# Norm roots in groups, a bias round trip on another queue, and a row scale on GpSimd in a two-layer decoder trunk

### What does this kernel compute?

```python
for l in range(DEPTH):                      # 2 layers
    h = rms_norm(x, norm_pre[l]);  u = h @ w_in[l]
    oa = diff_attention(a_q, a_k, a_v, lam, rel_bias)      # first mixer: 4 heads, two score maps each
    oa = rms_norm(oa, da_subln[l]) * (1 - lam_init)        # the row scale
    ob = mla_attention(q_nope, q_rope, k_nope, k_rope, v)  # second mixer: 8 heads
    oc = sliding_window_attention(c_q, c_k, c_v, sinks[l], rel_bias)  # third
    y = (g0 * ((oa * silu(a_z)) @ w_br_a[l]) + g1 * ((ob * silu(b_z)) @ w_br_b[l])
         + g2 * ((oc * silu(c_z)) @ w_br_c[l]))
    x = x + rms_norm(y @ w_out[l], norm_post[l])
    x = x + sigmoid(x @ w_ple_gate[l]) * (p[l] @ w_ple_proj[l])
# rms_norm: y * rsqrt(mean(y*y) + EPS) * w
```

### What was edited?

In the setup ScalarE's queue, no longer SyncE's, writes the bias row to HBM and loads it back, ahead of the squares. The roots are taken on GpSimd in four groups of four tiles, each when its squares are there, and the first weight loads are issued behind the second group. VectorE alternates: four bias tables, then four normed tiles, three times, then the last four tiles; there are four tile buffers in place of two, each with a semaphore of its own. In the first mixer the whole row-scale chain runs on GpSimd within `a_u`, as plain two-operand steps; `a_scale` is gone. On TensorE the product of an older job comes behind the last score piece of a job, not behind the first. The eight projections `bz 0` move from the last `a` head to the front of the first `b` head, whose units are placed in the first half of its jobs.

```diff
     ("a", 2): [("lat", t) for t in range(16)] + four("aq", 3) + four("ak", 3) + four("kv"),
-    ("a", 3): four("bq", 0) + four("bk", 0) + four("bv", 0) + eight("bz", 0),
-    ("b", 0): four("bq", 1) + four("bk", 1),
+    ("a", 3): four("bq", 0) + four("bk", 0) + four("bv", 0),
+    ("b", 0): eight("bz", 0) + four("bq", 1) + four("bk", 1),
     ("b", 1): four("bq", 2) + four("bk", 2) + four("bv", 1) + eight("bz", 1)[:4],
...
             total = total * 0.9
+        if hk == ("b", 0):
+            total = total * 0.5
         done = 0
...
                     scores(n, p)
-                if p == 0:
+                if p == np_ - 1:
                     for j in DUE.get(n, []):
...
             if s in (3, 11) and hd > 0:
-                act.wait_ge(s_nw.h, s_nw.at("rows", l, hd - 1, half))
                 act.wait_ge(s_ua.h, s_ua.at(l, hd - 1, half))
...
         act.activation(out=ang, in_=ang, func=AF.Sin, scale=-0.5, bias=halfpi[:, 0:1]).then_inc(s_seta.h, s_seta.mark("s2"))
+
+        act.wait_ge(s_setv.h, s_setv.at("tv"))
+        act.dma_start(out=scr_d.ap(), in_=tvec[0:12, :]).then_inc(s_scr.h, s_scr.mark("t", by=16))
+        act.wait_ge(s_scr.h, s_scr.at("t"))
+        act.dma_start(out=Thk, in_=AP(scr_d, 0, [[1, 128], [383, 12], [1, 256]])).then_inc(s_scr.h, s_scr.mark("thk", by=16))
         for t in range(NT):
...
-        def a_scale(n):
-
-            st, hd, s = JOBS[n]
-            half = s // 8
-            dve.wait_ge(s_O.h, s_O.at(l, n // 4))
-            dve.wait_ge(s_nw.h, s_nw.n)
-            if hd > 0:
-                dve.wait_ge(s_ua.h, s_ua.at(l, hd - 1, half))
-            dd = d0[:, hd % 2, 8 * half:8 * half + 8]
-            dve.scalar_tensor_tensor(out=nc_[:, 0:8], in0=dd, scalar=EPS, in1=dd, op0=ALU.mult, op1=ALU.mult).then_inc(s_nw.h, s_nw.mark())
-            dve.wait_ge(s_nw.h, s_nw.n)
-            dve.scalar_tensor_tensor(out=nv[:, 0:8], in0=sqA[:, 8 * half:8 * half + 8], scalar=1.0 / 128.0, in1=nc_[:, 0:8], op0=ALU.mult, op1=ALU.add
-                                     ).then_inc(s_nw.h, s_nw.mark("rows", l, hd, half))
-            rsqrt_steps(dve, s_nw, rsA[:, 8 * half:8 * half + 8], 8, 0, s_ra, l, hd, half)
-
         def bc_scale(n):
...
                 merge(n - 1)
-            for j in DUE.get(n - 2, []):
-                if JOBS[j][0] == "a" and j % 8 == 7:
-                    a_scale(j)
             for j in DUE.get(n - 1, []):
...
         dve.tensor_copy(out=tvec[0:12, :], in_=PS(0, 383)[0:12, :]).then_inc(s_setv.h, s_setv.mark("tv"))
-
-        dve.wait_ge(s_sq.h, s_sq.at("x", NT - 1))
-        dve.tensor_scalar(out=nv[:, 0:16], in0=stat[:, 0:16], scalar1=1.0 / D_, scalar2=EPS, op0=ALU.mult, op1=ALU.add).then_inc(s_nw.h, s_nw.mark())
-        rsqrt_steps(dve, s_nw, stat[:, 16:32], 16, 0, s_nw)
-        dve.wait_ge(s_row.h, s_row.at("gpre0"))
-        for t in range(NT):
-            if t >= 2:
-                dve.wait_ge(s_hT[t % 2].h, s_hT[t % 2].at(0, t - 2))
-            dve.scalar_tensor_tensor(out=hn0[t % 2], in0=xall[t], scalar=stat[:, 16 + t:17 + t], in1=gpre0,
-                                     op0=ALU.mult, op1=ALU.mult).then_inc(s_hn.h, s_hn.mark(0, t))
-
-        for hd in range(12):
+        def tables(hd):
+
             c = tb0[hd % 2]
...
             dve.tensor_tensor(out=lo, in0=c, in1=hi, op=ALU.subtract).then_inc(s_bc.h, s_bc.mark(hd, "lo"))
+
+
+        for g in range(4):
+            for hd in range(4 * g, min(4 * g + 4, 12)):
+                tables(hd)
+            if g == 0:
+                dve.wait_ge(s_row.h, s_row.at("gpre0"))
+            dve.wait_ge(s_r0.h, s_r0.at(g))
+            for t in range(4 * g, 4 * g + 4):
+                if t >= 4:
+                    dve.wait_ge(s_h0[t % 4].h, s_h0[t % 4].at(t - 4))
+                dve.scalar_tensor_tensor(out=hn0[t % 4], in0=xall[t], scalar=stat[:, 16 + t:17 + t], in1=gpre0,
+                                         op0=ALU.mult, op1=ALU.mult).then_inc(s_hn.h, s_hn.mark(0, t))
         dve.tensor_copy(out=maskB, in_=maskAC[:, 0, 128:256])
...
+
+    def pool_rsqrt(pool, y, n, done, *key):
+
+        v = pv[:, 0:n]; c = pc[:, 0:n]
+
+        def step(ins):
+            ins.then_inc(s_ps.h, s_ps.mark())
+            pool.wait_ge(s_ps.h, s_ps.n)
+
+        step(pool.tensor_scalar(out=y.bitcast(I32), in0=v.bitcast(I32), scalar1=-0.5, scalar2=float(0x5f3759df), op0=ALU.mult, op1=ALU.add))
+        step(pool.tensor_scalar(out=v, in0=v, scalar1=-0.5, scalar2=None, op0=ALU.mult))
+        for it in range(3):
+            step(pool.tensor_tensor(out=c, in0=y, in1=y, op=ALU.mult))
+            step(pool.tensor_tensor(out=c, in0=c, in1=v, op=ALU.mult))
+            step(pool.tensor_scalar(out=c, in0=c, scalar1=1.5, scalar2=None, op0=ALU.add))
+            ins = pool.tensor_tensor(out=y, in0=c, in1=y, op=ALU.mult)
+            if it < 2:
+                step(ins)
+        ins.then_inc(done.h, done.mark(*key))
...
             half = s // 8
-            pool.wait_ge(s_ra.h, s_ra.at(l, hd, half))
+            pool.wait_ge(s_O.h, s_O.at(l, n // 4))
+            pool.wait_ge(s_ua.h, s_ua.n)
+            dd = d0[:, hd % 2, 8 * half:8 * half + 8]
+            pool.tensor_tensor(out=pc[:, 0:8], in0=dd, in1=dd, op=ALU.mult).then_inc(s_ps.h, s_ps.mark())
+            pool.tensor_scalar(out=pv[:, 0:8], in0=sqA[:, 8 * half:8 * half + 8], scalar1=1.0 / 128.0, scalar2=None, op0=ALU.mult
+                               ).then_inc(s_ps.h, s_ps.mark())
+            pool.wait_ge(s_ps.h, s_ps.n)
+            pool.tensor_scalar(out=pc[:, 0:8], in0=pc[:, 0:8], scalar1=EPS, scalar2=None, op0=ALU.mult).then_inc(s_ps.h, s_ps.mark())
+            pool.wait_ge(s_ps.h, s_ps.n)
+            pool.tensor_tensor(out=pv[:, 0:8], in0=pv[:, 0:8], in1=pc[:, 0:8], op=ALU.add).then_inc(s_ps.h, s_ps.mark())
+            pool.wait_ge(s_ps.h, s_ps.n)
+            pool_rsqrt(pool, rsA[:, 8 * half:8 * half + 8], 8, s_ra, l, hd, half)
+            pool.wait_ge(s_ra.h, s_ra.n)
             o = Ocp[half].rearrange("p (k e) c -> p k e c", e=2)
...
     def pool_program(pool):
-        first_loads(pool, 0)
+        for g in range(4):
+            pool.wait_ge(s_sq.h, s_sq.at("x", 4 * g + 3))
+            pool.wait_ge(s_r0.h, s_r0.n)
+            pool.tensor_scalar(out=pv[:, 0:4], in0=stat[:, 4 * g:4 * g + 4], scalar1=1.0 / D_, scalar2=EPS, op0=ALU.mult, op1=ALU.add
+                               ).then_inc(s_ps.h, s_ps.mark())
+            pool.wait_ge(s_ps.h, s_ps.n)
+            pool_rsqrt(pool, stat[:, 16 + 4 * g:20 + 4 * g], 4, s_r0, g)
+            if g == 1:
+                first_loads(pool, 0)
         stage_end(pool, "pool")
...
                          ).then_inc(s_xl[t // 4].h, s_xl[t // 4].mark("first", t // 4, by=16))
-        sp.wait_ge(s_setv.h, s_setv.at("tv"))
-        sp.dma_start(out=scr_d.ap(), in_=tvec[0:12, :]).then_inc(s_scr.h, s_scr.mark("t", by=16))
-        sp.wait_ge(s_scr.h, s_scr.at("t"))
-        sp.dma_start(out=Thk, in_=AP(scr_d, 0, [[1, 128], [383, 12], [1, 256]])).then_inc(s_scr.h, s_scr.mark("thk", by=16))
         for t in range(NT):
             sp.wait_ge(s_hn.h, s_hn.at(0, t))
-            sp.dma_start_transpose(out=hT[:, :, t * 128:(t + 1) * 128], in_=hn0[t % 2]).then_inc(s_hT[t % 2].h, s_hT[t % 2].mark(0, t, by=16))
+            sp.dma_start_transpose(out=hT[:, :, t * 128:(t + 1) * 128], in_=hn0[t % 4]).then_inc(s_h0[t % 4].h, s_h0[t % 4].mark(t, by=16))
         sp.wait_ge(s_bc.h, s_bc.at(11, "lo"))
         sp.dma_start(out=bc_d.ap(), in_=bC0.rearrange("p a b c -> p (a b c)")).then_inc(s_bcd.h, s_bcd.mark(by=16))
-        stage_end(sp, "sp", s_bcd, s_hT[0], s_hT[1])
+        stage_end(sp, "sp", s_bcd, *s_h0)
```

More of the change, by code:

```diff
@@ L238, in emit @@
     s_hT = [sem("dma_normed_transposed_%d" % i) for i in range(2)]
+    s_h0 = [sem("dma_first_normed_transposed_%d" % i) for i in range(4)]
+    s_r0 = sem("first_row_scales")
+    s_ps = sem("pool_scale_step")
     s_bm = sem("bias_matmul")
@@ L331, in emit @@
     rt = f32(4, 64)
+    pv = stat[:, 44:52]
+    pc = stat[:, 52:60]
     sqj = b16(384)
@@ L347, in emit @@
     Jsb = f32(128); maskAC = f32(2, 256)
+    hn0 += [b16(D_), b16(D_)]
     top[0] = M0
```

### Where does the old version spend its time?

How to read it: one execution, slowest core, us unless ns; L and a number is a source line. 1 busy time by engine, 2 the same in 40 slices (tenths; PEclk the granted TensorE clock), 3 DMA queues, 4 the chain that set the end, 5 groups by cost and what they waited for, 6 DMA issues and landing times.

```text
span 2798.5 us, 47789 instructions; the slowest of 8 cores (2754.4 to 2798.5 us)
## 1 busy us (share of the span) xinstructions
PE 2216.8 (79%) x13908; PEld 1099.4 (39%) x14026; DVE 1566.6 (56%) x3302; ACT 1355.4 (48%) x2974; POOL 1039.5 (37%) x1574
## 2 busy tenths in 40 slices
PE   0388878867778979998987887878676798899998
PEld 0134434344446334443332434334353553344443
DVE  1447777877774552223562678677777556322255
ACT  2045556557775642222342555646677666222233
POOL 0005333364445014553561515234452530355343
PEclk9989889578898989998778887876788899899999
DMA  9523324439997974662853243342999788565345
GB/s 201 91 31 54 69 52 69 85 63 154 174 157 122 164 119 36 79 72 72 179 153 49 38 71 61 63 71 61 144 158 172 128 124 150 76 68 69 48 143 151
DMA packets 827576, 282.68 MB, mean 101 GB/s; under 512 B 782220, under 2 KB 811320, under 8 KB 826936
## 3 DMA queue, kind: packets, MB, share of 16 engines
q1 hardware_dynamic: 686648, 230.44, 41.3%
q0 software_dynamic: 140672, 49.16, 17.1%
HBM read 137.81 MB, written 25.18 MB: 58 GB/s over the span
## 4 chain that ended last, share of the span: by engine, by line
PE 52%; DVE 12%; issue 11%; DMA 9%; SPq 8%; POOL 4%; ACT 3%; DVEq 1%; POOLq 0%; ACTq 0%
PE ps L535 12%; DMA arena<-arena 7%; PE ps L542 6%; PE ps L609 5%; SPq L1496 5%; PE ps L699 5%; PE ps L622 4%; PE ps L581 4%; PE ps L554 4%; DVE arena L1007 3%; DVE arena L1026 3%; PE ps L703 2%; PE ps L615 2%; PE ps L678 2%; ACT arena L840 1%
## 5 line engine op out<-in xcount | busy, mean ns | idle before, releaser
L699 PE MATMUL ps<-arena 96*128 96x512 bf16 (+7 forms) x1280 | 431.5, 406 | 225.0 <-DVE arena L1007 214.5
L1007 DVE TENSOR_SCALAR_CACHE_REDUCE arena<-ps 128x1024 f32<-128x1024 f32 (+7 forms) x512 | 495.8, 989 | 200.5 <-PE ps L703 91.4
L850 ACT ACTIVATE arena<-arena 128x1152 f32<-128x1152 f32 (+15 forms) x256 | 306.1, 1201 | 150.7 <-DVE arena L1007 149.9
L535 PE MATMUL ps<-arena 128*128 128x512 bf16 x1504 | 362.9, 381 | 17.0 <-SPq L507 15.4
L856 ACT ACTIVATE arena<-arena 128x1152 bf16<-128x1152 f32 (+15 forms) x256 | 306.3, 1198 | 130.6 <-DMA arena<-arena 77.2
L1187 DVE SCALAR_TENSOR_TENSOR arena<-arena,ps 128x512 f32<-128x512 f32 x192 | 132.1, 688 | 384.2 <-ACT arena L910 382.0
L1007 DVE TENSOR_SCALAR_CACHE_REDUCE arena<-ps,arena 128x128 f32<-128x128 f32 (+7 forms) x256 | 208.6, 817 | 211.9 <-PE ps L706 115.8
L910 ACT ACTIVATE arena<-ps 128x512 f32<-128x512 f32 x192 | 114.6, 597 | 415.3 <-PE ps L542 415.3
L1314 POOL TENSOR_TENSOR arena<-arena 128x512 f32<-128x512 f32 x96 | 129.6, 1350 | 377.4 <-ACT arena L797 377.3
L609 PE MATMUL ps<-arena 128*128 128x512 bf16 x792 | 217.4, 423 | 62.9 <-SPq L507 24.8
L699 PEld LDWEIGHTS ps<-arena 64*128 64x128 bf16 (+1 forms) x1280 | 97.8, 101 | 388.0 <-issue 373.5
(11 more groups left out here) (177 smaller groups left out, 3739.4 us busy)
## 6 DMA issues: line engine op xcount, KB each, us to landing
arena<-w_in POOLq DMA_DIRECT2D x68, 256.0 KB, 6.8
arena<-x SPq DMA_DIRECT2D x32, 512.0 KB, 13.0
arena<-arena SPq DMA_TRANSPOSE x588, 3.6
x_scr<-arena SPq DMA_DIRECT2D x16, 512.0 KB, 3.2
arena<-x_scr SPq DMA_DIRECT2D x16, 512.0 KB, 4.3
out<-arena SPq DMA_DIRECT2D x16, 512.0 KB, 3.2
u_scr<-arena SPq DMA_DIRECT2D x14, 512.0 KB, 3.7
arena<-u_scr SPq DMA_DIRECT2D x14, 512.0 KB, 6.3
```

The costliest lines, as they stand in the source:

```text
L535: pe.matmul(PS(pg), WG[wb][:, kc, br, :], hT[:, kc, tb * 512:(tb + 1) * 512], start=kc == 0, stop=kc == 7)
L699: mm = pe.matmul(ps[:, 0:b - a], q, kr[hd % 2][p0:p0 + K, a:b], start=True, stop=True)
L850: ins = act.activation(out=buf[:, 0:N], in_=buf[:, 0:N], func=AF.Exp, scale=-1.0, bias=mn[:, 4 * (n % 4) + 2 * m + (last // 2):4 * (n % 4) ...
L1007: dve.tensor_scalar(out=buf[:, c0:c0 + w], in0=PSP((pair + 2 * p) % 4)[:, 0:w], scalar1=0.0, scalar2=start, op0=ALU.add, op1=ALU.min, accu ...
```

### How long did it take before?

| what | value |
|---|---|
| time, median of 3 runs | 2783.76 us (2779.03 to 2784.77) |
| profiled execution | 2800.11 us, span 2798.5 us on the slowest core |
| spans of the 8 cores | 2754.4 to 2798.5 us |
| TensorE matmul busy | 2216.8 us (79%) |
| VectorE busy | 1566.6 us (56%) |
| ScalarE busy | 1355.4 us (48%) |
| GpSimd busy | 1039.5 us (37%) |

### Did it help?

Run time went down by 1.4%.

| kernel | time as a ratio of the kernel before, 95% interval | spans of the 8 cores in the profiled execution |
|---|---|---|
| changed | 0.9861 (0.9844 to 0.9878) | 2721.6 to 2745.7 us, mean 2734.6 |
| before | 1 | 2754.4 to 2798.5 us, mean 2775.3 |

On the 2783.76 us of before the ratio makes 2745 us, 39 us less (34 to 43). The ratio leaves out executions in which one die ran at a lower clock; the plain median of all 22, 2756.84 us, has them in it.

What follows compares the result with a forecast made beforehand. It took the setup's late transpositions and lone bias tables, and VectorE and TensorE waiting by turns in the first mixer, as the bounds; 20 + 2 x (15 + 7) = 64 us, shaded to 50, gave 2734 us, between 2695 and 2770.

Steps and rivals of the forecast that it cites:

- The setup: Before the first projection: tables and tiles alternate, four buffers; setup ends near 95 us in place of 117, counted as 20 us.
- named only as a risk: In the setup: weight loads now fall onto the transpositions, the reason given for taking only 20 us off.
- The row scale: First mixer: eight chains of 5 us leave VectorE, 40 us a layer, of which 15 were counted on the path.
- the way to a slower kernel: GpSimd's longer chain and eight gate units hold up ScalarE and transposing queue 20 us a layer, setup gives 10: 2805; slower 0.08.
- The product behind the last score piece: First mixer: the product fills some of TensorE's 56.6 us of waits for VectorE's evictions, 7 us a layer.
- The gate projections: Eight move from last first-mixer head to a stretch with TensorE busy 29 of 45 us; counted nothing, gain ahead, loss behind.
- The shading for the clock: Whole kernel: the sum of 64 us was shaded to 50 because the denser mixer may be granted less clock.
- the sum, 50 us: Whole kernel: 20 for the setup plus 2 x (15 + 7) for the layers is 64 us, shaded to 50.

### Why was the prediction right, and where its sum was not?

The main cause of the measured outcome, 0.9861 (39 us), is the shorter setup: the first projection starts at 90.9 us in place of 118.6, 27.7 us earlier, and the kernel before with the new setup alone took 0.9922 of its time, 22 us less (15 to 29). Behind it the attention stage gives 17 us net: the row scale on GpSimd is worth 30 us there (20 to 41; 0.9813 with the setup, the row scale and the new place of the product, against 0.9922 with the setup alone), and the moved gate projections take 13 us back.

- **The setup: 20 us were counted, 27.7 us came.** The forecast put the first normed tile near 48 us, the last transposition's issue near 85 and the end near 95 in place of 117. Of these 22 us it counted 20, for weight loads that fall onto the transpositions. Measured: the first tile at 53.27 us, the end of the last issue at 85.42 (54.64 + 30.78), the first projection at 90.9. The transpositions took no harm from the weights (30.78 us of issue, 35.31 before), and behind the last of them stood 5 us and not 10. What the forecast named only as a risk was the strongest part: with the five weight loads put back to the start alone, the bias landed at 61.55 us and not 44.83, and the setup ended at 107.1 us, 16.2 us later. With the tables put back behind the tiles it ended at 100.1, 9.2 us later. Both together are 25 of the 27.7; what the grouped roots, the bias on another queue and the four buffers give alone was not tried.
- **The row scale: 15 us a layer were counted; 15 came with the gate projections in their old place, about 10 with them moved.** The step that 40 us a layer leave VectorE and 15 of them lie on the path held: without the move of the projections the row scale's move is worth 30 us for two layers. In the changed kernel it is worth less: with the chain alone put back on VectorE, it took 0.9927 of the time before and not 0.9861, 18 us. By heads the second and the fourth head of the first mixer gain 19.7 us a layer, more than was counted; the third and the first head of the second mixer lose 10.8 us. There GpSimd had work of its own that others wait for: in the third head, from 385.06 to 397.80 us it makes no latent tile, 8.3 us of that for the chain, and ScalarE waits for it 34.6 us against 18.1 us with the chain on VectorE. That GpSimd's chain and the gate work could hold up ScalarE stood in the forecast only as the way to a slower kernel, with 20 us a layer, and not as a deduction from the likely sum; the first head of the second mixer did become 17.4 us longer a layer. The time given for that way, 2805 us, does not follow from its terms: 40 us lost and 10 gained make 2814.
- **The product behind the last score piece: 7 us a layer were counted, nothing was found.** The step that failed is that TensorE's waits for VectorE's evictions, 56.6 us in the first three heads, are gaps which a product behind the last piece fills. With the product back behind the first piece these waits are shorter, 39.3 us for 47.3, and no head is longer (the four heads of the first mixer and the first of the second together 1023.9 us in both layers, 1029.5 with the change; the whole 0.9867, interval 0.9805 to 0.9928). What shortened the waits was the row scale's move: with it back on VectorE they are 58 to 66 us over the cores, for 42 to 47. Why the new order lengthens them was not followed further.
- **The gate projections: nothing was counted, gain ahead and loss behind; they cost 13 us.** Their move is that from the last head of the first mixer into the first head of the second. With it alone undone, the kernel took 0.9813 and not 0.9861. In the last head of the first mixer they cost 1.8 us once VectorE is relieved; in the first head of the second mixer they make 56.2 us of 48.1, where GpSimd's gate products are 26% of the chain of work that this head hangs on, and 6% with the projections put back. With the row scale on VectorE the forecast of nothing would have held: 0.9927 with the projections moved, 0.9922 without. The forecast took room on TensorE (29 of 45 us busy) for room in the head; the engine to ask was GpSimd.
- **The shading for the clock: 14 us were taken off, and no run shows them.** The granted clock in the profile's rows is 0.63 in the last head of the first mixer and 0.66 in the first of the second, for 0.65 and 0.70 before, but 0.93 in the second head of the first mixer for 0.84 (means of stretches with both levels, 1.2 and 2.4 GHz); the mean over the cores is 0.883 after and 0.885 before. That the sum, 50 us, came within 11 us of the measured 39 is in part luck: the setup gave 8 us more than was counted, and the first mixer with the first head of the second gave 18 us in the traces (1047.4 to 1029.5) where 44 were counted; the cut of 14 us took up part of that.

### What carries over to other kernels?

In a first stage that waits for its input, hold back the loads that nobody needs yet: here five weight loads cost 16 us by sharing the transfers with the input that everything hangs on. Work moved off a busy engine goes into another engine's queue in program order, so look for what stands behind it there, head by head: the same move gained 20 us a layer in two heads and lost 11 in two others. And when two parts of a change relieve the same head, test each alone and on top of the other, since the second may have only its cost left: here the gate projections' move cost nothing without the row scale's, and 13 us with it.

### What did the runs show of the hardware that was not expected?

GpSimd's steps of a few elements took five to seven times as long while VectorE ran an operation with two operands in SBUF, and started 1.2 us apart in place of about 0.35. In the setup of the changed kernel, under VectorE's four normed tiles of 53.27 to 58.14 us, and just behind them:

```profile
53.57 1.06 POOL L1238 TENSOR_SCALAR arena<-arena 128x4 f32<-128x4 f32 x1 [0.16 <-POOL arena L1237]
54.79 1.02 POOL L1239 TENSOR_TENSOR arena<-arena 128x4 f32<-128x4 f32 x1
55.95 1.05 POOL L1236 TENSOR_TENSOR arena<-arena 128x4 f32<-128x4 f32 x1
57.14 1.05 POOL L1237 TENSOR_TENSOR arena<-arena 128x4 f32<-128x4 f32 x1
58.36 0.22 POOL L1238 TENSOR_SCALAR arena<-arena 128x4 f32<-128x4 f32 x1 [0.16 <-POOL arena L1237]
```

Each of the first four steps ends 0.05 to 0.1 us behind one of VectorE's tiles (1.28 us each, overlapping; 4.87 us for four). In the mixer the step at 385.62 us took 1.58 us where its like took 0.24, and it ended 0.1 us behind VectorE's merge:

```profile
385.29 1.82 DVE L1038 SCALAR_TENSOR_TENSOR arena<-arena 128x1536 bf16<-128x1536 f32 x1 [0.17 <-DVE arena L1034]
```

The two long steps among the 21 of the row-scale chain, of 2.13 and 2.33 us, end 0.1 us behind merges of 2.35 us in the same way. While VectorE evicted from PSUM (387.23 to 391.8 us), the chain's steps took 0.20 to 0.24 us. The wait goes the other way too: a step of VectorE on one column, 0.22 us at other times, took 0.59 us beside a latent tile of GpSimd and ended with it, at 385.1 us:

```profile
384.38 0.72 POOL L1353 TENSOR_TENSOR arena<-arena 128x256 bf16<-128x256 f32 x1 [3.25 <-DMA arena<-arena]
384.52 0.59 DVE L1034 SCALAR_TENSOR_TENSOR arena<-arena 128x1 f32<-128x1 f32 x1
```

A chain of dependent small steps on GpSimd therefore can meet VectorE's long operations one by one, and slow them in its turn. The Trainium skill, "SBUF — State Buffer", section "SBUF: two separate sides", calls the pair of ports that the two engines share an exclusive lock: of a VectorE operation with two SBUF inputs and a GpSimd operation that reads SBUF, the one that starts first has the pair for its whole length, and the other waits. The traces agree both ways, with 1.05 us for 0.20 and 1.58 for 0.24 on GpSimd, and 0.59 for 0.22 on VectorE.
